# Hyena layer: two convolutions placed behind the second filters' windows, two bank copies placed ahead of a sine

**Trace summary.** One profiled execution on the slowest core, in us unless ns is written; L12 is line 12 of the kernel. 1 busy time (PEld: TensorE's weight loads), 2 busy tenths in 40 slices (PEclk: granted clock), 3 DMA queues, 4 the chain that ended last, 5 costly groups with the idle time before them and its releaser, 6 DMA issues. The chain is left out here.

```text
span 2272.9 us, 36991 instructions
## 1 busy us (share of the span) xinstructions
PE 2179.3 (96%) x15736; PEld 1927.6 (85%) x15736; DVE 1549.9 (68%) x2315; ACT 892.5 (39%) x1264; POOL 2.3 (0%) x8
## 2 busy tenths in 40 slices
PE   7999999999999999999998998999899999999998
PEld 5899999877899899968997787898699975658997
DVE  4877877646887797758877356386777754657545
ACT  3444443217534454435444453343543421015342
POOL 0000000000000000000000000000000000000000
PEclk9999999999999999999999899999999998999999
DMA  9866687421688598715886111300287841204550
GB/s 394 319 249 240 249 316 311 167 104 41 244 324 336 227 358 324 302 69 221 337 324 238 64 62 51 111 4 2 84 333 297 318 169 53 90 1 186 194 185 37
DMA packets 65746, 450.79 MB, mean 198 GB/s; under 512 B 8023, under 2 KB 9240, under 8 KB 12696
## 3 DMA queue, kind: packets, MB, share of 16 engines
q1 hardware_dynamic: 65624, 449.09, 51.4%
HBM read 448.01 MB, written 1.05 MB: 198 GB/s over the span
## 5 line engine op out<-in xcount | busy, mean ns | idle before, releaser
L494 PEld LDWEIGHTS banks<-ffn_h_split,ffn_weights_split 128*128 128x128 f32 x7392 | 897.8, 192 | 13.4 <-DVE ffn_weights_split L569 4.7
L494 PE MATMUL banks<-ffn_h_split,ffn_weights_split 128*128 128x256 f32 x7392 | 902.5, 283 | 6.6 <-DVE ffn_h_split L590 6.5
L730 DVE TENSOR_TENSOR ffn_weights_split<-weight_ring,ffn_weights_split 128x2048 fp32r<-128x2048 f32 x224 | 512.8, 2289 | 237.4 <-ACT ffn_weights_split L636 237.4
L636 ACT CAST ffn_weights_split<-weight_ring 128x2048 fp32r<-128x2048 f32 x224 | 426.4, 1903 | 176.6 <-PE banks L509 166.2
L509 PE MATMUL banks<-ffn_weights_split,ffn_hidden_split 128*128 128x512 f32 x1512 | 356.6, 391 | 2.4 <-DVE ffn_hidden_split L667 2.4
L509 PEld LDWEIGHTS banks<-ffn_weights_split,ffn_hidden_split 128*128 128x128 f32 x1512 | 280.9, 189 | 58.7 <-DVE ffn_hidden_split L667 2.8
L604 ACT ACTIVATE ffn_arena<-banks 128x256 f32<-128x256 f32 x154 | 59.1, 384 | 499.9 <-PE banks L494 499.8
L690 DVE CUSTOM_DVE_ANT_0 weight_ring<-weight_ring,first_arena,cols 128x1024 f32<-128x1024 f32 x200 | 245.4, 1281 | 0.4 <-ACT first_arena L646 0.4
L899 PE MATMUL banks<-h,weight_ring 128*128 128x256 f32 x544 | 123.3, 386 | 3.8 <-PEq L84 3.8
L899 PEld LDWEIGHTS banks<-h,weight_ring 128*128 128x128 f32 x544 | 104.7, 194 | 25.5 <-issue 11.3
L674 DVE TENSOR_TENSOR ffn_arena<-banks,ffn_arena 128x256 f32<-128x256 f32 x154 | 65.1, 423 | 46.8 <-ACT ffn_arena L604 46.8
(11 more groups left out here) (360 smaller groups left out, 2160.8 us busy)
## 6 DMA issues: line engine op xcount, KB each, us to landing
weight_ring<-in_weights SPq DMA_DIRECT2D x407, 1024.0 KB, 4.9
first_arena<-in_norm_rows SPq DMA_DIRECT2D x12, 512.0 KB, 7.2
first_arena<-in_c_rows SPq DMA_DIRECT2D x4, 512.0 KB, 11.0
first_arena<-in_ctx_rows SPq DMA_DIRECT2D x2, 1024.0 KB
h<-in_ctx SPq DMA_DIRECT2D x1, 1024.0 KB, 17.9
side<-in_x SPq DMA_DIRECT2D x1, 1024.0 KB
x<-in_x_rows SPq DMA_DIRECT2D x1, 1024.0 KB
hyena_arena<-in_hy_filt SPq DMA_DIRECT2D x1, 1024.0 KB
```

What stands on the lines that cost most here:

```text
L494: last = nc.tensor.matmul(bank[:, half * T:half * T + T], w[:, x, sl], hs[:, k, y, :], start=(k == 0 and x + y == 0), stop=(k == DT - 1 an ...
L636: nc.scalar.copy(wsplit[:, c % S, 0, :], raw).then_inc(self.split_hi.sem, 1)
L730: nc.vector.tensor_tensor(wsplit[:, c % S, 1, :], core.wbuf[:, (self.first + at(c)) % NSLOT, :], wsplit[:, c % S, 0, :].bitcast(F32), ALU. ...
```

**Starting point.**

| what | before |
|---|---|
| median of three runs | 2273.48 us (2269.82 to 2280.96) |
| the profiled execution's own time, its span | 2274.73 us, 2272.9 us |
| TensorE (PE) busy in the span | 2179.3 us, 96% |
| VectorE (DVE) busy | 1549.9 us, 68% |
| ScalarE (ACT) busy | 892.5 us, 39% |
| mean granted TensorE clock of the span | 0.980 |
| the Hyena layer's projections | from before 1843 to 1971.8 us |
| a projection at 1964.67 (32 instructions of TensorE) | 7.17 us |
| last product of the first convolution ends on VectorE | 1958.56 us |
| first two filter pairs of the second filters, TensorE | 1961.05 us, 3.70 us long |
| first window of the second filters starts on VectorE | 1964.46 us |
| four instructions of a window on VectorE | 0.69 us each |
| waits of TensorE near 2010 and near 2042 | 0.24 and 0.68 us; 2.15 us |
| granted clock, 2008 to 2011 and 2042 to 2050 | 1.00, 1.00 |

**Task.**

```python
def hyena_filters(l, w1, b1, w2, b2, w3, b3, freq, filt_out):
    ...
    hdn = jnp.sin(fr * (z @ w1.astype(f32) + b1.astype(f32)))
    hdn = jnp.sin(fr * (hdn @ w2.astype(f32) + b2.astype(f32)))
    hdn = jnp.sin(fr * (hdn @ w3.astype(f32) + b3.astype(f32)))
    h = (hdn @ filt_out.astype(f32)).reshape(l, 2, HY_ORDER, D_MODEL)
    ...
    return h * window

def hyena_mixer(a, w_in, conv_w, w1, b1, w2, b2, w3, b3, freq, filt_out, skip, w_out):
    u = short_conv(a @ w_in, conv_w).astype(jnp.float32)
    v, x1, x2 = jnp.split(u, 3, axis=-1)
    filt = hyena_filters(l, w1, b1, w2, b2, w3, b3, freq, filt_out)
    z = v
    for n, gate in enumerate((x1, x2)):
        z = gate * long_conv(z, filt[:, 0, n], filt[:, 1, n], skip[n])
    return z.astype(a.dtype) @ w_out
```

**Modification.** ScalarE copies the first two transposed banks before the third sine instead of after it. VectorE runs convolution 10 behind the four windows of the second filters instead of behind the last product, and convolution 11 behind all four windows instead of between the second and the third. No instruction is added or removed, and TensorE's order is unchanged.

```diff
@@ block.scalar
             keep(3)
             sines(1)
             keep(4)
+            turned(0, 0)
             sines(2)
-            turned(0, 0), turned(0, 1)
+            turned(0, 1)
             keep(5), keep(6)
             spectra(0, 0), spectra(0, 1)
@@ block.vector
             conv(6)
             for m in range(4):
                 product(0, m)
-                conv(7 + m)
-            window(1, 0), window(1, 1)
-            conv(11)
-            window(1, 2), window(1, 3)
+                if m < 3:
+                    conv(7 + m)
+            window(1, 0), window(1, 1), window(1, 2), window(1, 3)
+            conv(10), conv(11)
             gate(0, 0), gate(0, 1)
```

**Estimate beforehand.** TensorE was taken to bound the kernel, busy 96% of the span. The terms 1.9 + 6.3 + 1.4 + 2.2 sum to at most 11.8 us; with one clock term partly lost, 10.5 us, so 2263.0 us, range 2259.5 to 2271.5.

**Outcome.** The edit hardly moved the run time (-0.38%).

The changed kernel takes 2266.99 us, the median of eight runs (2262.76 to 2270.29), against 2273.41 us before (2269.82 to 2280.96, eight runs). The ratio is 0.9962, with a 95% interval of 0.9949 to 0.9975: by the ratio 8.6 us less, between 5.7 and 11.6. The two medians by themselves differ by 6.4 us. The profiled execution took 2262.76 us, its span is 2261.0 us.

A forecast was written before the change was run, and what follows sets the result against it.

The forecast's parts named there:

- filters start earlier behind the sine: Behind the third sine: with the copies ahead of it, the first filters start at about 1876.3 instead of 1878.22, saving 1.9 us.
- filters and projection at the upper clock: Behind the third sine: filters take 3.70 instead of 7.19 us, the projection 7.17 instead of 9.95, giving 6.3 us back.
- shorter wait ahead of the first inverse: Ahead of the first inverse: second windows begin earlier, TensorE's wait shrinks from 3.37 to 2.0 us, saving 1.4 us.
- first inverse back at the upper clock: First inverse: behind the shorter wait it may take 7.07 instead of 9.27 us, giving back up to 2.2 us.
- that TensorE sets the pace and that time saved there stays saved: Whole kernel: TensorE is busy 96% of the span, so a saving around the change should reach the end.
- that the sine would not be delayed: Third sine: VectorE releases it, so it stays where it is although the first bank copies now precede it.
- the first clock term: Filters and projection behind the third sine: clock back from 0.50 once only idle pieces of at most 0.7 us remain, 6.3 us.
- that a wait of 2.0 us ahead of the inverse might cost no clock: First inverse: since 2.15 us idle near 2042 cost no clock, the shrunken wait may cost none either, returning 2.2 us.
- one clock term as partly lost: Discount on the clock gains of 6.3 and 2.2 us: 10.5 us taken instead of at most 11.8 us.

**Why the prediction was right, and where a step missed.**

The forecast was 2263.0 us, in a range of 2259.5 to 2271.5; measured were 2266.99 us. The main cause of the faster kernel, 2266.99 against 2273.41 us (ratio 0.9962, 0.9949 to 0.9975), is that TensorE keeps its upper clock behind the third sine. In the trace before, it was idle for 2.47 us between two groups of transposes; the first filters and the first 5.7 us of the next projection ran at a granted clock of 0.50, and the two took 7.19 and 9.95 us. In the trace after they take 3.70 and 7.17 us, at a clock of 1.00. When the copies were left behind the sine and TensorE only got matmuls on constants to do in the wait, the two came back to the same 3.70 and 7.17 us, with the wait as long as before, the layer was 7.10 us shorter, 6.7 of them in this place, and the kernel's ratio was 0.9977 (0.9959 to 0.9995).

The 10.00 us that the layer lost in the two traces split like this:

| term | forecast | measured, before to after |
|---|---|---|
| filters start earlier behind the sine | 1.9 us | 4.96 - 3.01 = 1.95 us from the first transposes to the filters |
| filters and projection at the upper clock | 6.3 us | (7.19 - 3.70) + (9.95 - 7.17) = 6.27 us |
| shorter wait ahead of the first inverse | 1.4 us | 3.37 - 2.04 = 1.33 us |
| first inverse back at the upper clock | up to 2.2 us | 9.27 - 8.83 = 0.44 us |

- Right: that TensorE sets the pace and that time saved there stays saved. From the end of the first inverse to the start of the output projection TensorE takes 55.01 us in both traces, and from the second two of the first filters to the first two of the second ones 65.83 us in both, so nothing was lost again inside the layer; TensorE's one new wait, 0.52 us for the sine, is part of the 1.95 us. VectorE's convolutions were taken into a time in which it had waited for the inverse (3.17 us before, nothing after), and ScalarE's copies into one in which it waited for the sine's input.
- Right: that the sine would not be delayed. It starts 2.54 us behind the first transposes, against 2.53.
- Right in cause and size: the first clock term. 0.4 us of the 1.95 us ahead of it are clock as well: the second transposes took 1.46 us before and 1.07 after. So the clock gave back about 6.7 us in this place, and the wait proper 1.55.
- Right in its size, 1.4 against 1.33 us: the shorter wait ahead of the first inverse. But it came from one convolution alone. Convolution 11 had stood ahead of the third window until 1.34 us after that window's filters were there. The forecast also named the other one, whose move let the first of these windows begin earlier; VectorE waited 1.71 us behind the second window anyway, so by these rows that gained nothing. No run moved only one of them.
- Missed: that a wait of 2.0 us ahead of the inverse might cost no clock, since one of 2.15 us near 2042 cost none. The inverse took 8.83 us behind the 2.04 us, and 9.89 us with the convolutions moved alone, against 7.14 in the one execution in which the wait was filled with matmuls on constants. The comparison with a single harmless wait of the same length was the wrong step. The very wait it was taken from, 2.15 us ahead of the output projection, left that projection at 7.10 us in the trace before and at 8.80 in the trace after. So a pause's length alone did not tell what it costs: this one cost nothing in one trace and 1.7 us in the other.
- The prediction took one clock term as partly lost, which is why its sum of 10.5 us lies near the layer's 10.00 in spite of that step. How near is in part luck: behind an equal wait the inverse differed by 1.1 us between two traces. The whole kernel gained 8.6 us by the ratio, between 5.7 and 11.6. The difference of the medians, 6.4 us, is smaller; one pair of traces can't say how far clock losses elsewhere, like the 1.7 us behind the layer, make it up.
- The two parts measured singly: with only ScalarE's two copies moved the layer was 7.92 us shorter and the kernel's ratio 0.9969 (0.9957 to 0.9980); with only VectorE's two convolutions moved 0.70 us and 0.9984 (0.9969 to 0.9998).

The clock's behaviour agrees with the Trainium skill, TensorE: Matmul & The Clock Gate, section "What's actually happening": it says that there are two states, 1.2 and 2.4 GHz, that the throttled one is the default and activity releases it, and that the number of matmuls which still run slowly at the start of activity is "run-variable". The trace's two levels, 0.50 and 1.00, agree, and so does the clock of 1.00 when matmuls on constants filled the wait; the 8.80 and 7.10 us of the output projection behind an equal wait vary in the same manner. The same page, section "HAM oscillation — how this bites in real kernels", advises, for thin matmuls, to restructure the loop so that TensorE does its work ahead of a wait for a DMA in one piece. Here the waits were for ScalarE and VectorE, not for a DMA, and the layer lost 6.7 us of clock to one of them.

**What to carry to other kernels.**

In a kernel bound by TensorE, price a wait of it by the matmuls behind it as well: here a wait of 2.47 us, of which 1.55 us could be saved, cost 6.7 us more through the clock, and equal instructions with different lengths (3.70 and 7.19 us) show such places at once. Work of other engines that nobody needs yet (here a convolution whose gate TensorE needs 21 us later) goes behind what TensorE waits for, and copies that free a bank go ahead of an instruction that has to wait for its input anyway. Where the wait can't be removed, matmuls on constants held the clock in the two places tried: behind the third sine they gave back 6.7 us in the trace, and ahead of the first inverse 1.7 us, in a single execution.

**What the runs showed that was not expected.**

The wait of 2.15 us ahead of the output projection is the same in all six traces (one of each kernel), and the projection behind it took 7.10 or 7.11 us in five of them and 8.80 in one. The first inverse took 9.27, 9.57 and 8.83 us behind three equal waits of 3.37 us (the kernel before, only the copies moved, only the first wait filled), and 8.83 and 9.89 behind two of 2.04 (the changed kernel, only the convolutions moved). So single losses of clock varied by more than a microsecond between these traces, and a longer wait did not reliably cost more.

The part ahead of the layer has the same instructions in all six kernels, yet the layer began at 1857.33, 1853.68, 1860.27, 1855.79, 1857.76 and 1864.77 us. This spread of 11 us is larger than the change's effect, which is why the layer's own length, not the span, was compared. What makes it up was not followed.
